# Taking the weight units of a down stage's last two token tiles in turns of two

## The edit

The last two token tiles of each down stage no longer run one after the other: TensorE takes units 0 and 1 for the first of them and then for the second, then units 2 and 3 for both, and so on, with units 8, 9 and 10 as the last turn. The second of the two gives each unit back. GpSimd issues nine requests before the first of these two tiles' roots, and the last two after both post roots. On ScalarE and VectorE the post-norms of the two tiles stand together, ahead of the first one's pre-norm. Behind the second down stage the history rows of the next layer's first part are set between the post roots and the last two requests, no longer at the start of the next layer. The second block's PSUM pairs are dealt out in another order, so that the last two tiles use pairs 2 and 3 (before: 1 and 3).

```diff
+DOWN_RUNS = ((0, 1), (2, 3), (4, 5), (6, 7), (8, 9, 10))
...
-DB_PAIRS = (1, 2, 3, 0, 1, 2, 0, 1, 3)
+DB_PAIRS = (1, 2, 3, 0, 2, 0, 1)
...
-            def down_product(u, k, give_back):
+            def down_units(u, k, units, give_back):
...
-                pairs_of[u] = k
-                own(2 * k, D_POST, u)
-                own(2 * k + 1, D_POST, u)
-                for ui in range(NPAIR // 2):
+                for ui in units:
...
                     if give_back and ui < NPAIR // 2 - 1:
                         m.then_inc(D_UNIT.h, D_UNIT.up(q))
                         release[q] = (D_UNIT, q)
-                m.then_inc(O_MM.h, O_MM.up(u))
-                if give_back:
-                    release[q] = (O_MM, u)
+                if ui == NPAIR // 2 - 1:
+                    m.then_inc(O_MM.h, O_MM.up(u))
+                    if give_back:
+                        release[q] = (O_MM, u)
+
+            def down_open(u, k):
+                pairs_of[u] = k
+                own(2 * k, D_POST, u)
+                own(2 * k + 1, D_POST, u)
+
+            def down_product(u, k):
+                down_open(u, k)
+                down_units(u, k, range(NPAIR // 2), False)
+
+            def down_last_two(u, k, u2, k2):
+                down_open(u, k)
+                down_open(u2, k2)
+                for units in DOWN_RUNS:
+                    down_units(u, k, units, False)
+                    down_units(u2, k2, units, True)
...
-                for t in DA_TILES:
-                    down_product((l, "d", t), k, t == DA_TILES[-1])
+                for t in DA_TILES[:-2]:
+                    down_product((l, "d", t), k)
                     k = (k + 1) % 4
+                down_last_two((l, "d", DA_TILES[-2]), 1, (l, "d", DA_TILES[-1]), 2)
...
-                for t, k in zip(DB_TILES, DB_PAIRS):
-                    down_product((l, "d", t), k, t == DB_TILES[-1])
+                for t, k in zip(DB_TILES[:-2], DB_PAIRS):
+                    down_product((l, "d", t), k)
+                down_last_two((l, "d", DB_TILES[-2]), 2, (l, "d", DB_TILES[-1]), 3)
...
-                for t in DB_TILES[:-1]:
+                for t in DB_TILES[:-2]:
                     squares_post((l, "d", t))
                     squares_pre((l, "d", t))
+                squares_post((l, "d", DB_TILES[-2]))
                 squares_post((l, "d", DB_TILES[-1]))
+                squares_pre((l, "d", DB_TILES[-2]))
...
-                for t in DB_TILES[:-1]:
+                for t in DB_TILES[:-2]:
                     post_norm((l, "d", t))
                     pre_norm((l, "d", t))
+                post_norm((l, "d", DB_TILES[-2]))
                 post_norm((l, "d", DB_TILES[-1]))
+                pre_norm((l, "d", DB_TILES[-2]))
...
             for l in range(L):
-                if l:
-                    pool_history(l, 0)
-                    conv_history(l, 0)
...
-                for t in DA_TILES[:-1]:
+                for t in DA_TILES[:-2]:
                     root((l, "d", t), "post")
                     root((l, "d", t), "pre")
-                weights(11)
+                weights(9)
+                root((l, "d", DA_TILES[-2]), "post")
                 root((l, "d", DA_TILES[-1]), "post")
+                weights(2)
+                root((l, "d", DA_TILES[-2]), "pre")
                 root((l, "d", DA_TILES[-1]), "pre")
...
-                for t in DB_TILES[:-1]:
+                for t in DB_TILES[:-2]:
                     root((l, "d", t), "post")
                     root((l, "d", t), "pre")
-                weights(11)
+                weights(9)
+                root((l, "d", DB_TILES[-2]), "post")
                 root((l, "d", DB_TILES[-1]), "post")
+                if l + 1 < L:
+                    pool_history(l + 1, 0)
+                    conv_history(l + 1, 0)
+                weights(2)
+                root((l, "d", DB_TILES[-2]), "pre")
```

More of the change, by code:

```diff
@@ L863, in run_act @@
                         squares_pre(u)
-                for t in DA_TILES[:-1]:
+                for t in DA_TILES[:-2]:
                     squares_post((l, "d", t))
                     squares_pre((l, "d", t))
+                squares_post((l, "d", DA_TILES[-2]))
                 squares_post((l, "d", DA_TILES[-1]))
+                squares_pre((l, "d", DA_TILES[-2]))
                 for i in range(NPAIR):
@@ L1051, in run_dve @@
                                           h3[:, :, 1022:1024]).then_inc(D_HALO.h, D_HALO.up(l))
-                for t in DA_TILES[:-1]:
+                for t in DA_TILES[:-2]:
                     post_norm((l, "d", t))
                     pre_norm((l, "d", t))
+                post_norm((l, "d", DA_TILES[-2]))
                 post_norm((l, "d", DA_TILES[-1]))
+                pre_norm((l, "d", DA_TILES[-2]))
                 for i in range(NPAIR):
```

## What the kernel has to compute

```python
h = rmsnorm(x, g_pre_mix)
z = h @ w_in                                   # 1024 x 2048: v, gb, gc, u
out, new_pool = multiscale_pool(v, pool_buf, offset)      # trailing means of 2, 4, 8, 16 rows, less the token
ya = einsum('btgc,gcd->btgd', out, pool_mix) * pool_scale
conv_out, new_conv = causal_dwconv(gc * u, conv_buf, conv_w)
yb = gb * conv_out
mix = concat([head_rmsnorm(ya, 4), head_rmsnorm(yb, 8)]) @ w_out
x = x + rmsnorm(mix, g_post_mix)
h = rmsnorm(x, g_pre_ffn)
up, new_ffn = causal_dwconv(h @ w_up, ffn_buf, ffn_conv_w)       # 1024 x 5632
f = (silu(up[..., :2816]) * up[..., 2816:]) @ w_down             # 2816 x 1024
x = x + rmsnorm(f, g_post_ffn)
```

## Baseline

| what | value |
|---|---|
| median of 3 runs | 2879.67 us (2878.59 to 2881.53) |
| span of the profiled execution, slowest of 8 cores | 2871.7 us (cores from 2853.9); its own device time is not listed beside the span |
| granted TensorE clock, median of the two dies | 0.982 and 0.981 of full speed |
| busy share: TensorE, VectorE, ScalarE, GpSimd | 94%, 65%, 48%, 40% |
| DMA, mean over the span | 124 GB/s moved; HBM 169 GB/s |
| chain that ended last: TensorE, DMA, VectorE, issue, ScalarE, GpSimd | 79%, 7%, 5%, 5%, 2%, 2% |

### Its profile

How to read it: one execution, slowest core, us unless ns; L and a number is a source line. 1 busy time by engine, 2 the same in 40 slices (tenths; PEclk the granted TensorE clock), 3 DMA queues, 4 the chain that set the end, 5 groups by cost and what they waited for, 6 DMA issues and landing times.

```text
span 2871.7 us, 44555 instructions; the slowest of 8 cores (2853.9 to 2871.7 us)
## 1 busy us (share of the span) xinstructions
PE 2713.1 (94%) x14528; PEld 1427.4 (50%) x14528; DVE 1873.7 (65%) x1924; ACT 1376.2 (48%) x2322; POOL 1162.5 (40%) x1665
## 2 busy tenths in 40 slices
PE   4798999999999799999999989999999989999998
PEld 2453444565465344466556434446645634445653
DVE  3577874675477787377457788557736778746763
ACT  4575442454276544255347644335526754424542
POOL 3353542333355454234245454324315635423431
PEclk8898999999999899999999999999999999999999
DMA  8439764844644994493470887476446097638432
GB/s 194 95 68 237 158 116 108 173 84 75 146 87 94 223 169 77 128 163 68 104 162 27 180 189 143 94 143 126 74 120 143 16 249 155 119 88 169 74 63 79
DMA packets 223187, 357.47 MB, mean 124 GB/s; under 512 B 143664, under 2 KB 144560, under 8 KB 222960
## 3 DMA queue, kind: packets, MB, share of 16 engines
q0 software_dynamic: 45504, 164.12, 34.1%
q1 hardware_dynamic: 177456, 190.50, 25.0%
HBM read 415.79 MB, written 69.84 MB: 169 GB/s over the span
## 4 chain that ended last, share of the span: by engine, by line
PE 79%; DMA 7%; DVE 5%; issue 5%; ACT 2%; POOL 2%; SPq 0%; DVEq 0%; POOLq 0%; ACTq 0%
PE psum_all L620 22%; PE psum_all L656 22%; PE psum_all L639 19%; PE psum_all L555 13%; DMA sb_h<-sb_hs 4%; DMA sb_w<-wts 3%; PE psum_all L597 2%; DVE sb_hs L892 2%; ACT sb_hs L737 1%; POOL sb_w L1081 1%; DVE sb_tp L900 1%; POOL sb_ss L1096 1%; DVE sb_r L974 1%; PE psum_all L568 0%; PE psum_all L576 0%
## 5 line engine op out<-in xcount | busy, mean ns | idle before, releaser
L1199 POOL TENSOR_TENSOR sb_r<-sb_r 128x1024 bf16<-128x1024 f32 (+1 forms) x176 | 439.8, 2499 | 633.1 <-DVE sb_r L989 388.9
L639 PE MATMUL psum_all<-sb_h,sb_w 128*128 128x512 bf16 x2816 | 635.3, 388 | 46.2 <-DVE sb_tp L900 26.6
L656 PE MATMUL psum_all<-sb_h,sb_w 128*128 128x370 bf16 x4224 | 664.0, 320 | 5.2 <-DVE sb_r L989 4.1
L620 PE MATMUL psum_all<-sb_w,sb_r 128*128 128x512 bf16 (+1 forms) x2992 | 647.6, 379 | 0.0
L555 PE MATMUL psum_all<-sb_h,sb_w 128*128 128x368 bf16 (+2 forms) x3072 | 502.6, 318 | 42.6 <-DMA sb_h<-sb_hs 24.3
L656 PEld LDWEIGHTS psum_all<-sb_h,sb_w 128*128 128x128 bf16 x4224 | 412.6, 98 | 256.5 <-issue 8.7
L639 PEld LDWEIGHTS psum_all<-sb_h,sb_w 128*128 128x128 bf16 x2816 | 279.1, 100 | 400.7 <-issue 86.5
L620 PEld LDWEIGHTS psum_all<-sb_w,sb_r 128*128 128x128 bf16 (+1 forms) x2992 | 294.3, 99 | 351.9 <-issue 2.9
L555 PEld LDWEIGHTS psum_all<-sb_h,sb_w 128*128 128x128 bf16 x3072 | 301.5, 99 | 216.7 <-issue 52.6
L892 DVE SCALAR_TENSOR_TENSOR sb_hs<-sb_x,sb_ss,sb_g 128x1024 bf16<-128x1024 f32 (+1 forms) x136 | 246.8, 1815 | 232.7 <-POOL sb_ss L1096 195.4
L900 DVE SCALAR_TENSOR_TENSOR sb_tp<-psum_all,sb_ss,sb_g 128x1024 f32<-128x1024 f32 (+1 forms) x136 | 174.0, 1279 | 280.9 <-POOL sb_ss L1096 269.1
(11 more groups left out here) (69 smaller groups left out, 2064.2 us busy)
## 6 DMA issues: line engine op xcount, KB each, us to landing
sb_w<-wts POOLq DMA_DIRECT2D x312, 512.0 KB, 8.8
res<-sb_x SPq DMA_DIRECT2D x112, 512.0 KB, 5.1
sb_x<-res SPq DMA_DIRECT2D x112, 512.0 KB, 5.4
sb_x<-xp SPq DMA_DIRECT2D x32, 512.0 KB, 5.9
sb_g<-gains SPq DMA_DIRECT2D x17, 512.0 KB, 9.5
yp<-sb_x SPq DMA_DIRECT2D x16, 512.0 KB, 2.9
sb_h<-sb_hs SPq DMA_TRANSPOSE x130, 4.1
res<-sb_x SPq DMA_DIRECT2D x7, 256.0 KB, 24.9
```

The costliest lines, as they stand in the source:

```text
L620: m = pe.i.matmul(bank(2 * k + hf, 0, 512, p), src[kt].ap(a - base, a - base + p), w.ap(c0, c0 + 512), start=kt == 0, stop=kt == NPAIR - 1)
L639: m = pe.i.matmul(bank(ua_pair[l, i, t_] * 2 + c, 0, 512), w.ap(c0, c0 + 128), hv[kt].ap(512 * c, 512 * c + 512), start=kt == 0, stop=kt = ...
L656: m = pe.i.matmul(bank(k, 0, 370), w.ap(c0, c0 + 128), hv[kt].ap(a - 2, a + 368), start=kt == 0, stop=kt == KT - 1)
L1199: pool.i.tensor_tensor(dst, b_r[:, g:g + n], b_r[:, v:v + n], ALU.mult).then_inc(P_GATE.h, P_GATE.up((l, blk, i)))
```

## Timing with the edit

Slower: a run takes 2.0% more time than it did.

The kernel after takes 2939.75 us (median), the kernel before 2880.0 us in the same rounds: ratio 1.0198, 95% interval 1.0181 to 1.0215. It is 2.0% slower. Two of the five runs of the kernel after fell in a slower state in which one die shows a lower granted clock; without them its median is 2937.53 us, and all ratios here leave such runs out. The span of its profiled execution is 2938.2 us (its own device time 2939.75 us).

A forecast was written before the change was run, and what follows sets the result against it. The prediction took TensorE as the limit almost everywhere in the down stages and mixer, with pauses at the seams behind down stages. It summed -4.1 - 5.1 + 0.5 = -8.7 us to 2871 us, range 2863 to 2878.

The forecast's parts named there:

- The step that failed: Behind the down stage: nine requests spread over its last 12 us make the weight waits (part of 15.4 us) vanish.
- The expected gain into the mixer: Three seams from down stage to mixer: parts following the pooling start 1 to 2 us earlier, 1.7 us times 3, 5.1 us.
- a second chain: Seam into the mixer: history, GpSimd sums, VectorE pooling, ready 10.7 us behind the down stage instead of 11.3.
- slow matmuls: Seam into the mixer: 40 matmuls in 7.8 us, 195 ns each, counted as part of the loss to weights.
- The expected gain into the second up stage: Seam into the second up stage: 4.1 us of waits for taps go, as VectorE is free about 1 us earlier.
- The end: At the very end of the kernel: two tiles' norms share VectorE and ScalarE, costing +0.5 us.
- The way to be slower that the prediction named: Seams into the mixer: doubled norm work delays first parts 3 us each, freed weights buy nothing, 2887 us; slower 0.08.

## Review

### Why the prediction was wrong

**The main cause, which the prediction did not have.** It forecast 8.7 us less, 2871 us: 5.1 us at the seams into the mixer, since weight requests would go out some 10 us earlier, and 4.1 us at the seams into the second up stage, less 0.5 us at the very end. Measured were 2939.75 against 2880.0 us, ratio 1.0198. The early requests go out 1.5 us ahead of the DMA transpose that turns the tile ahead of the last two. Alone such a transpose lands in 3.1 us, behind the requests in about 30 us. The last tile's squares need the staging buffer that it reads, so ScalarE stood still for up to 15.0 us at a seam, and behind it GpSimd, VectorE and TensorE (up to 12.6 us, and then a stretch at 0.50 of full clock). That happened at six seams, whose stages grew by 58.4 us in sum, and at none in layer 3, where the tiles are not turned: there the second up stage even became 1.5 us shorter. With one more wait, requests only once that tile has been turned, the loss was gone (ratio to the kernel before 1.0003, 0.9992 to 1.0013). With a staging buffer of its own for the last tile the transpose still took 31.3 us and the loss was gone as well (1.0002, 0.9991 to 1.0013). The unchanged kernel, made to wait for its own 30 us transpose at the same seams, lost 4.0%. So the cause needs both: a transpose behind a burst of weights, and a waiter.

**The step that failed** is a term that the prediction put at nothing without a reason: what nine requests, spread over the last 12 us of the stage, do to the other transfers of those 12 us. The rest of that step came true: in layer 1, ahead of the second up stage, the first of them went out 11.6 us ahead of the stage's end, and the waits for weights vanished (15.4 us in 14 waits became 1.6 in one). But its sum counts only what the requests bring. The transpose of a normed tile, and the engine that waits for its staging buffer, have no term in it, and they cost the 58.4 us. The trace of before could have shown it: a transpose issued at 1468.46, behind the burst of weights, landed after 30.6 us, one issued at 1458.96, ahead of it, after 3.1 us (DMA issues of two short windows, us to landing last):

```profile
sb_w<-wts POOLq DMA_DIRECT2D x6, 512.0 KB, 13.3
sb_h<-sb_hs SPq DMA_TRANSPOSE x1, 30.6
```
```profile
sb_h<-sb_hs SPq DMA_TRANSPOSE x1, 3.1
```

The slow one is that of the last tile but one, whose buffer is needed again only by the following stage's norms. The change moved the burst ahead of the transpose one tile earlier, whose buffer the last tile needs at once.

**Why 30 us.** During the slow transpose of the kernel after (1500.0 to 1530.4 us) the DMA engines took packets of the two queues nearly one for one (queue, kind: packets, MB, share of 16 engines):

```profile
q0 software_dynamic: 1262, 4.65, 93.7%
q1 hardware_dynamic: 1084, 0.38, 8.1%
```

One transpose alone is 1056 packets and 0.26 MB in the window of a fast one. Here 1262 packets of the weight queue held the 16 engines for 93.7% of 30.4 us, 0.36 us each on average, and each small packet came behind about one of them. The Trainium skill, page "DMA: Bandwidth & Descriptors", section "Queues, rings and completion order", says that each DMA engine goes round the queues that have work and changes only at the end of a packet. The nearly equal counts fit that; they do not show how much one turn holds. That this is the reason was read from the counts and not tried with other packet sizes.

**The expected gain into the mixer: 5.1 us, measured none.** The prediction held that a second chain (history, sums on GpSimd, pooling on VectorE) would be ready 10.7 us behind the down stage instead of 11.3, and the following parts 1 to 2 us earlier. With a staging buffer of its own for the last tile, so that nothing waits for the slow transpose, the pooling was ready 12.2 us behind the stage, and the mixer stages took 132.0 us, before 131.9 to 132.1. The wait for weights became waits for VectorE: at each of the three seams 2.0 us ahead of the pool mix (L581) and 1.5 us ahead of the z product (L568), where before 3.8 to 6.0 us went to weights (waits in the seam into layer 2's mixer):

```profile
PE psum_all L581 <- DVE sb_r L959: 2.0, 1, 2.0
PE psum_all L568 <- DVE sb_r L990: 1.5, 1, 1.5
```

The term that was mis-sized is the norm work that now stands ahead of the sums. GpSimd's root of the last tile but one (L1130 and L1133) looks like this in the timeline of the seam into layer 2's mixer (L939 is the last tile's residual add on VectorE, L1219 the sums, L959 the pooling):

```profile
1477.44 1.23 DVE L939 TENSOR_TENSOR sb_x<-sb_x,sb_tp 128x1024 f32<-128x1024 f32 x1
...
1477.59 1.13 POOL L1130 TENSOR_TENSOR sb_ss<-sb_ss,sb_cst 128x1 f32<-128x1 f32 x1 [1.01 <-ACT sb_hs L766]
...
1478.86 0.56 POOL L1133 TENSOR_TENSOR sb_ss<-sb_ss,sb_cst 128x1 f32<-128x1 f32 x1
...
1479.57 3.45 POOL L1219 TENSOR_TENSOR sb_r<-sb_r 128x366 f32<-128x366 f32 x3
...
1484.75 0.57 DVE L959 SCALAR_TENSOR_TENSOR sb_r<-sb_r 128x352 bf16<-128x352 f32 x1 [0.19 <-POOL sb_r L1227]
```

The sums begin 6.4 us behind the stage's end (1473.2); in the kernel before they began 5.6 us behind it (1469.2), so that setting the history earlier bought nothing:

```profile
1474.82 3.45 POOL L1182 TENSOR_TENSOR sb_r<-sb_r 128x366 f32<-128x366 f32 x3
```

The root's first operation, 0.19 us elsewhere, ends only with VectorE's add. The Trainium skill, page "SBUF — State Buffer", section "Who interferes with whom", says that a VectorE operation with two SBUF inputs contends with a GpSimd operation that reads SBUF, and that the ports they share are an exclusive lock; these rows agree.

The prediction also counted slow matmuls with the weights: 40 in 7.8 us, 195 ns each. They are slow by the clock, granted at 0.66 of full speed on average just behind TensorE's wait for weights, and with the own staging buffer the low stretch only moved behind the waits for VectorE (stretches of 5 us: busy us and counts of TensorE, its weight loads, VectorE, ScalarE and GpSimd, then clock, DMA share, GB/s; first the kernel before, then that run):

```profile
1475.00:1480.00 5.00, 5.00 (x24) 2.80 (x23) 3.78 (x5) 1.05 (x2) 4.43 (x7) 0.66 1.09 173
```
```profile
1485.00:1490.00 5.00, 4.41 (x18) 2.37 (x19) 1.76 (x4) 3.72 (x6) 3.62 (x8) 0.66 1.08 172
```

Moving both tiles' pre-norms out of the seam as well shows the gain that had been there: 56 matmuls of the same width took 8.52 us, 152 ns each at the full clock, and the first four parts 22.2 us instead of 27.1. But where those norms went, they stalled the pool mix of the fourth and the eighth part by 2.7 us each in the seam that was read, and 24 matmuls took 4.78 us instead of 3.58 behind it, the mixer stages became 133.9 to 137.1 us, and the kernel was 0.41% slower than before.

**The expected gain into the second up stage: 4.1 us, measured 1.5, in layer 3 alone.** In layers 0 to 2, with the own staging buffer, that stage took 0.3 to 2.3 us more than before; all waits for the taps were 5.5 us in 4 times, before 4.1 in 4. The prediction had VectorE free for the taps 1 us earlier. In layer 1 its first tap began 7.7 us behind the stage's first product, before 7.3 us, since the second tile's post-norm and the pre-norm of the tile ahead of it now stand in front of the taps.

**The end: +0.5 us forecast, 0.9 measured** (98.3 against 97.4 us from the last down stage's start). The order of size was right; 0.9 us is one execution of each kernel.

**The way to be slower that the prediction named** (doubled norm work, 2887 us) was too small and had the wrong mechanism: with the last tile's own staging buffer that work cost about what the early weights gave. The figure also does not follow from its own terms: 2879.67 us and three times 3 us, with 0.5 us at the end, make 2889 us, or 2885 us with the gain at the taps kept.

### What to carry to other kernels

Before you send a large transfer earlier, list the small transfers that then stand beside or behind it, and for each who waits for its landing and how soon: here a 3 us transpose became 30 us, and a pair of staging buffers turned that into a stall of four engines. A wait ended by weights can hide a second chain that is a microsecond shorter; see how early that one is ready before you count the weight wait as a gain. Look at the order, not at the lead alone: the same nine requests sent about 5 us later, once the transpose had landed, cost nothing against the kernel before, while all eleven sent behind the last two tiles' post-norm roots cost 1.3%.

### What the runs showed of the hardware that was not expected

A DMA transpose of 128 x 1024 bf16 took 3.0 to 3.1 us alone, and 25.3 to 31.8 us, over all cores and runs, at the seams where it went out 1.5 us behind the first of a burst of weight loads (29.0 to 31.8 us on the slowest core of each run). On GpSimd a 128 x 1 operation that began 0.15 us after a VectorE add of 1.23 us took 1.13 us instead of 0.19.
